# Banded attention with split values: four mixing matmuls a unit in place of six, the halves of the product added outside TensorE

## The chip, the cores and the metric

One core of a Trainium2 chip runs the whole program in one launch. The metric is the device time of a run in microseconds (us), the median of several runs. Beside it stands one execution taken by the hardware profiler: its rows give start and duration of the instructions on TensorE (PE; its weight loads are PEld), VectorE (DVE), ScalarE (ACT), GpSimd (POOL) and SyncE (SP).

## The reference, cut to what matters

The program is two blocks on a sequence of 1024 positions of width 1024, in fp32. The change lies in the last mixer of the second block, a sliding-window attention: 16 query heads of 64 dims, two key/value groups of eight heads each, blocks of 128 queries against a band of 256 keys (the block before and the own one), with a bias, a sink for each head and a mask.

```python
def block_fn(args):
    qn, kn, vn, mn = args
    s = jnp.einsum('bqhgd,bkhd->bhgqk', qn, kn).astype(jnp.float32) + pos_bias
    s = jnp.where(mn[None, None, None], s, NEG_INF)
    m = jnp.maximum(jnp.max(s, axis=-1, keepdims=True), sink)
    p = jnp.exp(s - m)
    p = p / (jnp.sum(p, axis=-1, keepdims=True) + jnp.exp(sink - m))
    return jnp.einsum('bhgqk,bkhd->bqhgd', p.astype(vn.dtype), vn)
```

The last product, probabilities times values, is what the change computes in another way. After it comes `(o * silu(z)) @ w_out`.

## The kernel before, in words

**Split products.** Matmuls of the dense layers run on pairs: an operand is cut into a high part (type fp32r) and a low part (what is left of it), and a product is three matmuls, high x high, high x low, low x high (`products`, lines 591 to 597). One such matmul of 128 rows, 128 output rows and 512 columns is the common instruction of the kernel.

**The attention loop.** The work is cut into 32 units, numbered by group (2), block (8) and quarter (2): unit `u` holds four heads of one block. A unit of the first block of a group has one chunk of 128 keys (units 0, 1, 16, 17), the others have two. Every engine runs `for u in range(32 + 4)` with its own list of steps, written out by hand, and the engines meet on semaphores only. The steps of unit `u` are spread over the turns `u` to `u + 4`:

- TensorE, `scores` (line 932): four fp32 products of queries and keys of unit `u`, counted as eight matmuls by the profile, into two PSUM banks; `gate_step` (lines 911 to 913): three matmuls of another layer, put between; `mix_values` (line 947) for unit `u - 4`; `turn` (line 943): transposes of the probabilities of unit `u - 3`, four for each chunk, into PSUM banks 0 and 1.
- VectorE, `soften` (line 1926): four reductions, one for each head, that add the bias and find the top; `keep_mixed` (line 1938): two copies of the mixed values of unit `u - 4` out of PSUM bank 2 into their places in Q (the queries there are no longer needed); a reciprocal of the sums (line 1969); the low parts of the turned probabilities of unit `u - 3` (line 1976), one for each chunk.
- ScalarE: the high parts of the turned probabilities (line 1421), which wait for the transposes and for the mixing of the unit before, since that reads the same buffer; then four exponentials (line 1427). In four turns it also reads a tile of the gate (line 1414), and at turns 14 and 15 it issues the load of the second group's bias (line 1441).
- GpSimd: it multiplies the exponentials by the reciprocals (line 572), and at some units cuts a weight slab in two (lines 402 and 409).

**The mixing.** Values of both groups lie side by side: `V[0]` holds the high parts and `V[1]` the low parts, each as 128 columns for a block of 128 keys, 64 for either group (line 200). A mixing matmul takes such a 128-column block as weights, so that the 128 output rows are the 64 dims of both groups, of which `keep_mixed` reads those of the unit's own group. Three matmuls a chunk go into PSUM bank 2. They wait for all low parts of the unit and for `o_read`, which says that bank 2 has been read.

**Before the loop** TensorE transposes the values, ScalarE makes their high parts (line 1406) and VectorE their low parts (line 1909), 512 columns at a time; TensorE waits for `v_split` (line 893) after another tile of matmuls. Behind the loop the attention output is gated and goes through the last projection.

The functions that the change touches, and what calls them:

Of the kernel before, what the change touches and what calls it, by code (L numbers as in the profile page):

```python
# [19 lines left out]
HEADS, HD = 16, 64  # L20
BLOCK = 128
# [107 lines left out]
def build(nc, x_in, vec_in, slab_in, ada_in, c_in, rel_in, sink_in, row_scratch, skew_scratch, out):  # L129
# [3 lines left out]
    with root:  # L133
# [3 lines left out]
        def sem(name):  # L137
            return root.enter_context(nc.semaphore(name))
# [49 lines left out]
        with ExitStack() as s:  # L188
            Q = sb(s, "q_then_o", [P, KT, S])
            KD = [sb(s, f"keys{n}", [P, S]) for n in range(2)]  # L190
            with ExitStack() as s2:
# [55 lines left out]
            sem(n) for n in ("scored", "top_done", "exp_done", "inv_done", "normed", "turned",  # L247
                             "turned_hi", "turned_split", "mixed", "o_read"))
        sink_negated, sink_set, az_ready = sem("sink_negated"), sem("sink_set"), sem("az_ready")
        az_done, ay_hi, ay_lo, out_done = sem("az_done"), sem("ay_hi"), sem("ay_lo"), sem("out_done")  # L250

        def hs(half):
# [52 lines left out]
        def piece(n, m):  # L305

            if (n, m) in POOL_LOWS:
                at = HALF * (pool_lows(n, m) % 2)
                if n in (KV, ATT):
                    return PB[3][:, :, :].rearrange("p a b -> p (a b)")[:, 4 + at:4 + at + HALF]  # L310
                return (UB[3] if n == MIX else T[1])[:, 16 + at:16 + at + HALF]
            return bank[6 + m % 2]

        def stat_bank(n, half):

# [274 lines left out]
        def _(pe):  # L590
# [299 lines left out]
                if b % 4 == 3:  # L890
                    last.then_inc(v_turned, 1)
            query_pair(3, (0,))
            pe.wait_ge(v_split, 2)

            def second_gate(j):

# [21 lines left out]
            def quad(u):  # L918
                group, rest = divmod(u, 16)
                blk, quarter = divmod(rest, 2)  # L920
                return group, blk, 4 * group + 2 * quarter
# [24 lines left out]

            def mix_values(u):

                _, blk, _ = quad(u)
                pe.wait_ge(turned_split, chunks(u + 1))  # L950
                if u >= 1:
                    pe.wait_ge(o_read, u)
                terms = []
                for chunk in range(1 if blk == 0 else 0, 2):
                    b = blk - 1 + chunk
                    terms.append((V[0][:, b, :], V[1][:, b, :], PT[0][:, chunk, :], PT[1][:, chunk, :]))
                products(bank[2], terms).then_inc(mixed, 1)


            for u in range(32 + 4):  # L960
# [67 lines left out]
        def _(act):  # L1028
# [374 lines left out]
                        weight_his(ATT_SLAB + 6 + j // 2, ATT_SLAB + 7 + j // 2)  # L1403
            for n in range(2):
                act.wait_ge(v_turned, n + 1)
                nc.scalar.copy(WH[0][:, 512 * n:512 * n + 512], bank[4 + n]).then_inc(v_hi, 1)


            for u in range(32 + 4):
                if u < 4:  # L1410
                    read_tile(Q_TILE + 12 + u, Q[:, 6 + u // 2, hs(u % 2)], scale=HD ** -0.5)
                if u in (7, 15, 23, 31):
                    n = (7, 15, 23, 31).index(u)
                    read_tile((Z_TILE + n, 3), ZR[n // 2][:, hs(n % 2)])
                if 3 <= u < 35:
                    w = u - 3
                    for chunk in range(first_chunk(w), 2):
                        act.wait_ge(turned, chunks(w, chunk + 1))
                        if w:
                            act.wait_ge(mixed, w)  # L1420
                        nc.scalar.copy(PT[0][:, chunk, :], bank[chunk]).then_inc(turned_hi, 1)
                if u < 32:
                    lo = BLOCK if (u % 16) // 2 == 0 else 0
# [56 lines left out]
        def _(dve):  # L1480
# [423 lines left out]


            for n in range(2):
                dve.wait_ge(v_hi, n + 1)
                cols = slice(512 * n, 512 * n + 512)
                nc.vector.tensor_tensor(WL[0][:, cols], bank[4 + n], WH[0][:, cols].bitcast(f32), ALU.subtract
                                        ).then_inc(v_split, 1)  # L1910

            def soften(u):
                group, rest = divmod(u, 16)
# [15 lines left out]
                                                   accum_out=neg_top[:, r, pos:pos + 1]).then_inc(top_done, 1)  # L1929

            def keep_mixed(w):
                group, rest = divmod(w, 16)
                blk, quarter = divmod(rest, 2)
                tile = 4 * group + 2 * quarter
                dve.wait_ge(mixed, w + 1)
                for side in range(2):
                    src = bank[2][HD * group:HD * group + HD, 2 * BLOCK * side:2 * BLOCK * side + 2 * BLOCK]
                    ins = nc.vector.tensor_copy(Q[HD * side:HD * side + HD, tile:tile + 2, BLOCK * blk:BLOCK * blk + BLOCK],
                                                src.rearrange("p (a b) -> p a b", a=2))
                ins.then_inc(o_read, 1)  # L1940

            def gated(n):
# [16 lines left out]
            for u in range(32 + 4):  # L1959
                if u < 32:  # L1960
                    soften(u)
                if u == 35:
                    gated_lo(0)
                if u >= 4:
                    keep_mixed(u - 4)
                if 1 <= u < 33:
                    r = (u - 1) % 4
                    dve.wait_ge(exp_done, u)
                    nc.vector.reciprocal(total[:, r, :], total[:, r, :]).then_inc(inv_done, 1)
                if u == 33:  # L1970
                    gated(0)
                if 3 <= u < 35:
                    w = u - 3
                    for chunk in range(first_chunk(w), 2):
                        dve.wait_ge(turned_hi, chunks(w, chunk + 1))
                        nc.vector.tensor_tensor(PT[1][:, chunk, :], bank[chunk], PT[0][:, chunk, :].bitcast(f32),
                                                ALU.subtract).then_inc(turned_split, 1)
# [114 lines left out]
```

## Time and profile before

| | us |
|---|---|
| median of 3 runs (2089.43 to 2089.9) | 2089.77 |
| the profiled execution's own time | 2088.51 |
| its span, from the first to the last instruction | 2086.8 |
| TensorE busy | 2064.3 |
| VectorE busy | 1231.7 |
| ScalarE busy | 650.7 |
| GpSimd busy | 748.9 |

The span is shorter than the execution's own time, since that holds the start and the end of the program too. Busy times are over the whole program; the attention loop lies between about 1771 and 1940 us of the span. Matmuls overlap in the pipeline: a matmul with a duration of 0.39 us starts 0.23 us after the one before. So the distance between starts is the time that one takes, and the duration is how long its result takes to arrive. On the other engines, too, an instruction can start before the end of the one before.

### The profile page before, as it was taken

The page shows a single profiled execution, that of the slowest core. Times are in us where ns is not written, and L with a number is a line of the kernel's source. Part 1 is how long each engine was busy: PE and PEld are TensorE (multiplying, and loading weights), DVE is VectorE, ACT ScalarE, POOL GpSimd, SP SyncE. Part 2 cuts the span into 40 slices and gives each one's busy share as a digit, 9 for nine tenths or more (in the row PEclk, how much of TensorE's full clock was granted, in tenths as well). Part 3 has the DMA queues.
Part 4 walks back from the last instruction along what each step waited for, and adds up shares of the span by engine and source line. Part 5 has one row for each costly group of instructions (what it writes and reads, how often), then busy time and mean ns, then how long its engine had stood idle before and what let it go on. Part 6 is the DMA issues. An engine that isn't in the chain of part 4 may idle for free.

```text
span 2086.8 us, 24768 instructions
## 1 busy us (share of the span) xinstructions
PE 2064.3 (99%) x9344; PEld 1694.1 (81%) x9344; DVE 1231.7 (59%) x1698; ACT 650.7 (31%) x1089; POOL 748.9 (36%) x441
## 2 busy tenths in 40 slices
PE   8999999999999999999999999999999999999998
PEld 7888888888888888888878888888888878777886
DVE  7999776555644456445676453453463570697565
ACT  7323345221122211222254122122121261676112
POOL 4555626222221222212276122122131462565623
PEclk9999999999999999999999999999999999999999
DMA  4231112322133222332112121121121120010202
GB/s 154 72 111 41 41 51 91 121 101 97 63 111 111 101 85 76 109 112 101 41 41 61 38 64 41 41 60 40 40 61 41 41 71 31 21 42 21 71 11 81
DMA packets 44749, 141.26 MB, mean 68 GB/s; under 512 B 5616, under 2 KB 9856, under 8 KB 44672
## 3 DMA queue, kind: packets, MB, share of 16 engines
q1 hardware_dynamic: 31632, 100.68, 15.1%
q10 hardware_dynamic: 13040, 39.54, 5.2%
q8 instruction: 51, 0.84, 0.2%
q14 instruction: 26, 0.21, 0.0%
HBM read 135.98 MB, written 7.36 MB: 69 GB/s over the span
## 4 chain that ended last, share of the span: by engine, by line
PE 80%; DVE 12%; POOL 4%; ACT 2%; issue 1%; DMA 0%; POOLq 0%; SPq 0%; ACTq 0%; DVEq 0%
PE psum L594 24%; PE psum L596 24%; PE psum L595 24%; DVE psum L1651 7%; POOL temp L444 2%; PE psum L932 1%; PE psum L943 1%; DVE psum L1504 1%; DVE norm_lo L1517 1%; POOL w_lo L409 1%; PE psum L911 1%; PE psum L661 1%; POOL ada_raw L444 0%; PE psum L663 0%; PE psum L662 0%
## 5 line engine op out<-in xcount | busy, mean ns | idle before, releaser
L409 POOL TENSOR_TENSOR w_lo<-w_raw,w_hi 128x1024 fp32r<-128x1024 f32 x174 | 441.6, 2554 | 972.5 <-ACT w_hi L1036 967.0
L594 PE MATMUL psum<-norm_hi,w_hi 128*128 128x512 f32 x1632 | 636.3, 390 | 0.3 <-ACT temp L1104 0.3
L596 PE MATMUL psum<-norm_hi,w_lo 128*128 128x512 f32 x1632 | 635.0, 389 | 0.0
L595 PE MATMUL psum<-norm_lo,w_hi 128*128 128x512 f32 x1632 | 634.9, 389 | 0.0
L594 PEld LDWEIGHTS psum<-norm_hi,w_hi 128*128 128x128 f32 x1632 | 306.4, 188 | 64.7 <-issue 0.9
L596 PEld LDWEIGHTS psum<-norm_hi,w_lo 128*128 128x128 f32 x1632 | 306.4, 188 | 63.8
L595 PEld LDWEIGHTS psum<-norm_lo,w_hi 128*128 128x128 f32 x1632 | 306.4, 188 | 63.3 <-issue 0.2
L1104 ACT ACTIVATE temp<-psum 128x512 f32<-128x512 f32 x160 | 93.9, 598 | 420.6 <-PE psum L596 393.7
L1567 DVE SCALAR_TENSOR_TENSOR stream<-psum,mods,stream 128x512 f32<-128x512 f32 x160 | 119.7, 750 | 172.5 <-PE psum L596 172.5
L1036 ACT CAST w_hi<-w_raw 128x1024 fp32r<-128x1024 f32 x158 | 159.2, 1047 | 138.8 <-PE psum L596 79.6
L1565 DVE TENSOR_TENSOR stream<-psum,stream 128x512 f32<-128x512 f32 x176 | 118.7, 689 | 83.8 <-PE psum L596 83.6
L1651 DVE SCALAR_TENSOR_TENSOR psum<-glu,vec,psum 128x1024 f32<-128x1024 f32 x116 | 149.6, 1290 | 4.1
L594 PE MATMUL psum<-ffn_y_hi,w_hi 128*128 128x512 f32 x352 | 138.2, 392 | 0.0
L595 PE MATMUL psum<-ffn_y_lo,w_hi 128*128 128x512 f32 x352 | 137.1, 389 | 0.0
L596 PE MATMUL psum<-ffn_y_hi,w_lo 128*128 128x512 f32 x352 | 137.0, 389 | 0.0
L1777 DVE CUSTOM_DVE_ANT_0 ada_raw<-ada_raw,c_act 128x1024 f32<-128x1024 f32 x64 | 117.2, 1889 | 0.0
L1856 DVE TENSOR_TENSOR temp<-temp 128x1024 f32<-128x1024 f32 x40 | 77.8, 1944 | 52.0 <-ACT temp L1104 50.4
L1750 DVE TENSOR_SCALAR psum<-temp,vec 128x1024 f32<-128x1024 f32 x22 | 28.3, 1288 | 134.9 <-ACT temp L1104 134.6
L444 POOL TENSOR_TENSOR temp<-temp 128x512 f32<-128x512 f32 x54 | 70.1, 1299 | 95.7 <-ACT temp L1054 66.9
L594 PE MATMUL psum<-pool_y_hi,w_hi 128*128 128x512 f32 x256 | 99.8, 390 | 0.0
L596 PE MATMUL psum<-pool_y_hi,w_lo 128*128 128x512 f32 x256 | 99.6, 389 | 0.0
L595 PE MATMUL psum<-pool_y_lo,w_hi 128*128 128x512 f32 x256 | 99.6, 389 | 0.0
(214 smaller groups left out, 2974.7 us busy)
## 6 DMA issues: line engine op xcount, KB each, us to landing
w_raw<-in_slabs SPq DMA_DIRECT2D x175, 512.0 KB, 3.5
ada_raw<-in_ada ACTq DMA_DIRECT2D x10, 3072.0 KB, 12.6
stream<-in_x SPq DMA_DIRECT2D x8, 512.0 KB, 9.3
out<-stream SPq DMA_DIRECT2D x8, 512.0 KB, 2.8
skew_scratch<-row_scratch ACTq DMA_DIRECT2D x1, 3072.0 KB, 17.6
ada_raw<-in_ada ACTq DMA_DIRECT2D x1, 2048.0 KB, 7.9
bias<-skew_scratch ACTq DMA_DIRECT2D x4, 512.0 KB, 4.2
c_act<-in_c ACTq DMA_DIRECT2D x1, 512.0 KB, 9.7
```

Source lines behind the costliest of these rows:

```text
L409: nc.gpsimd.tensor_tensor(WL[place][:, :], RAW[at % 2][:, :], WH[place][:, :].bitcast(f32), ALU.subtract).then_inc(slab_ready, 1)
L444: nc.gpsimd.tensor_tensor(dst, squares(n, m - 1) if k == 1 else dst, squares(n, m), ALU.add).then_inc(sum_done, 1)
L594: nc.tensor.matmul(dst, wh, xh, start=n == 0, stop=False)
L595: nc.tensor.matmul(dst, wh, xl, start=False, stop=False)
L596: last = nc.tensor.matmul(dst, wl, xh, start=False, stop=n == len(terms) - 1)
L1036: nc.scalar.copy(WH[place][:, :], RAW[at % 2][:, :]).then_inc(w_hi_done, 1)
L1104: nc.scalar.activation(dst, bank[b], func, scale=scale).then_inc(act_read, 1)
L1565: ins = nc.vector.tensor_tensor(part, src, part, ALU.add)
L1567: ins = nc.vector.scalar_tensor_tensor(part, src, mods[:, gate + e:gate + e + 1], part, ALU.mult, ALU.add)
L1651: step(nc.vector.scalar_tensor_tensor(ACC, window, w, ACC, ALU.mult, ALU.add))
L1777: ins = nc.vector.tensor_tensor_reduce(out=ADA[:, n, :], in0=ADA[:, n, :], in1=c_act[:, :], scale=1.0, scalar=0.0, op0=ALU.mult, op1=ALU.a ...
L1856: step(nc.vector.tensor_tensor(body(T[dst]), body(T[src]), T[src][:, 16 - width:16 - width + S], ALU.add))
```

## The change

High and low parts of one group's values now form one block of 128 columns: `V[group]` has the high part in columns 0 to 63 and the low part in columns 64 to 127. With such a block as weights, a matmul on the high parts of the probabilities gives high x high in output rows 0 to 63 and low x high in rows 64 to 127; a second one on the low parts of the probabilities adds high x low, and low x low, to the same rows. So there are two matmuls a chunk, and the output is the sum of the two halves of the rows. ScalarE copies the lower half (rows 64 to 127) to its place in Q, two instructions of 64x256, and VectorE adds the upper half to it there, two instructions of the same size.

With it the order of steps changes: `mix_values` runs over the high parts of all chunks first and waits for `turned_hi` only, then for `turned_split` chunk by chunk; ScalarE's copies stand ahead of its high parts and wait for `mixed`; VectorE's reciprocal stands ahead of `keep_mixed`; `keep_mixed` waits for `mixed_copied`. The values' high and low parts before the loop are made in four instructions each in place of two.

```diff
--- before.py
+++ after.py
@@ -247,6 +247,7 @@
             sem(n) for n in ("scored", "top_done", "exp_done", "inv_done", "normed", "turned",
                              "turned_hi", "turned_split", "mixed", "o_read"))
         sink_negated, sink_set, az_ready = sem("sink_negated"), sem("sink_set"), sem("az_ready")
+        mixed_copied = sem("mixed_copied")
         az_done, ay_hi, ay_lo, out_done = sem("az_done"), sem("ay_hi"), sem("ay_lo"), sem("out_done")
 
         def hs(half):
@@ -310,6 +311,22 @@
                     return PB[3][:, :, :].rearrange("p a b -> p (a b)")[:, 4 + at:4 + at + HALF]
                 return (UB[3] if n == MIX else T[1])[:, 16 + at:16 + at + HALF]
             return bank[6 + m % 2]
+
+        def values(n, group):
+
+            return bank[4 + n].rearrange("p (b c) -> p b c", b=4)[:, :, HD * group:HD * group + HD]
+
+        def mixed_part(side, part):
+
+            cols = slice(2 * BLOCK * side, 2 * BLOCK * side + 2 * BLOCK)
+            return bank[2][HD * part:HD * part + HD, cols].rearrange("p (a b) -> p a b", a=2)
+
+        def mixed_place(w, side):
+
+            group, rest = divmod(w, 16)
+            blk, quarter = divmod(rest, 2)
+            tile = 4 * group + 2 * quarter
+            return Q[HD * side:HD * side + HD, tile:tile + 2, BLOCK * blk:BLOCK * blk + BLOCK]
 
         def stat_bank(n, half):
 
@@ -890,7 +907,7 @@
                 if b % 4 == 3:
                     last.then_inc(v_turned, 1)
             query_pair(3, (0,))
-            pe.wait_ge(v_split, 2)
+            pe.wait_ge(v_split, 4)
 
             def second_gate(j):
 
@@ -946,15 +963,17 @@
 
             def mix_values(u):
 
-                _, blk, _ = quad(u)
-                pe.wait_ge(turned_split, chunks(u + 1))
+                group, blk, _ = quad(u)
+                pe.wait_ge(turned_hi, chunks(u + 1))
                 if u >= 1:
                     pe.wait_ge(o_read, u)
-                terms = []
-                for chunk in range(1 if blk == 0 else 0, 2):
-                    b = blk - 1 + chunk
-                    terms.append((V[0][:, b, :], V[1][:, b, :], PT[0][:, chunk, :], PT[1][:, chunk, :]))
-                products(bank[2], terms).then_inc(mixed, 1)
+                for part in range(2):
+                    for chunk in range(first_chunk(u), 2):
+                        if part:
+                            pe.wait_ge(turned_split, chunks(u, chunk + 1))
+                        last = nc.tensor.matmul(bank[2], V[group][:, blk - 1 + chunk, :], PT[part][:, chunk, :],
+                                                start=(part, chunk) == (0, first_chunk(u)), stop=(part, chunk) == (1, 1))
+                last.then_inc(mixed, 1)
 
 
             for u in range(32 + 4):
@@ -1403,7 +1422,8 @@
                         weight_his(ATT_SLAB + 6 + j // 2, ATT_SLAB + 7 + j // 2)
             for n in range(2):
                 act.wait_ge(v_turned, n + 1)
-                nc.scalar.copy(WH[0][:, 512 * n:512 * n + 512], bank[4 + n]).then_inc(v_hi, 1)
+                for group in range(2):
+                    nc.scalar.copy(V[group][:, 4 * n:4 * n + 4, 0:HD], values(n, group)).then_inc(v_hi, 1)
 
 
             for u in range(32 + 4):
@@ -1412,12 +1432,15 @@
                 if u in (7, 15, 23, 31):
                     n = (7, 15, 23, 31).index(u)
                     read_tile((Z_TILE + n, 3), ZR[n // 2][:, hs(n % 2)])
+                if u >= 4:
+                    w = u - 4
+                    act.wait_ge(mixed, w + 1)
+                    for side in range(2):
+                        nc.scalar.copy(mixed_place(w, side), mixed_part(side, 1)).then_inc(mixed_copied, 1)
                 if 3 <= u < 35:
                     w = u - 3
                     for chunk in range(first_chunk(w), 2):
                         act.wait_ge(turned, chunks(w, chunk + 1))
-                        if w:
-                            act.wait_ge(mixed, w)
                         nc.scalar.copy(PT[0][:, chunk, :], bank[chunk]).then_inc(turned_hi, 1)
                 if u < 32:
                     lo = BLOCK if (u % 16) // 2 == 0 else 0
@@ -1904,10 +1927,11 @@
 
 
             for n in range(2):
-                dve.wait_ge(v_hi, n + 1)
-                cols = slice(512 * n, 512 * n + 512)
-                nc.vector.tensor_tensor(WL[0][:, cols], bank[4 + n], WH[0][:, cols].bitcast(f32), ALU.subtract
-                                        ).then_inc(v_split, 1)
+                for group in range(2):
+                    dve.wait_ge(v_hi, 2 * n + 2)
+                    nc.vector.tensor_tensor(V[group][:, 4 * n:4 * n + 4, HD:2 * HD], values(n, group),
+                                            V[group][:, 4 * n:4 * n + 4, 0:HD].bitcast(f32), ALU.subtract
+                                            ).then_inc(v_split, 1)
 
             def soften(u):
                 group, rest = divmod(u, 16)
@@ -1929,14 +1953,10 @@
                                                    accum_out=neg_top[:, r, pos:pos + 1]).then_inc(top_done, 1)
 
             def keep_mixed(w):
-                group, rest = divmod(w, 16)
-                blk, quarter = divmod(rest, 2)
-                tile = 4 * group + 2 * quarter
-                dve.wait_ge(mixed, w + 1)
                 for side in range(2):
-                    src = bank[2][HD * group:HD * group + HD, 2 * BLOCK * side:2 * BLOCK * side + 2 * BLOCK]
-                    ins = nc.vector.tensor_copy(Q[HD * side:HD * side + HD, tile:tile + 2, BLOCK * blk:BLOCK * blk + BLOCK],
-                                                src.rearrange("p (a b) -> p a b", a=2))
+                    dve.wait_ge(mixed_copied, 2 * w + side + 1)
+                    dst = mixed_place(w, side)
+                    ins = nc.vector.tensor_tensor(dst, mixed_part(side, 0), dst, ALU.add)
                 ins.then_inc(o_read, 1)
 
             def gated(n):
@@ -1961,12 +1981,12 @@
                     soften(u)
                 if u == 35:
                     gated_lo(0)
-                if u >= 4:
-                    keep_mixed(u - 4)
                 if 1 <= u < 33:
                     r = (u - 1) % 4
                     dve.wait_ge(exp_done, u)
                     nc.vector.reciprocal(total[:, r, :], total[:, r, :]).then_inc(inv_done, 1)
+                if u >= 4:
+                    keep_mixed(u - 4)
                 if u == 33:
                     gated(0)
                 if 3 <= u < 35:
```

## Rows read from the trace of the kernel before

**Rows 1.** The page, part 1: busy us (share of the span) and instructions.

```profile
PE 2064.3 (99%) x9344; PEld 1694.1 (81%) x9344; DVE 1231.7 (59%) x1698; ACT 650.7 (31%) x1089; POOL 748.9 (36%) x441
```

**Rows 2.** Busy time in a stretch: start:end, length, each engine's us, clock, DMA.

```profile
1871.00:1908.80 37.80, 37.80 (x226) 29.11 (x225) 35.26 (x117) 28.38 (x92) 22.73 (x19) 1.00 0.05 15
```

**Rows 3.** Timeline of TensorE, one unit: start us, us, engine, line, operation.

```profile
1879.10 1.03 PE L943 MATMUL psum<-ident,probs 128*128 128x128 f32 x8
...
1881.93 0.39 PE L594 MATMUL psum<-w_hi 128*128 128x512 f32 x1
...
1883.33 1.03 PE L943 MATMUL psum<-ident,probs 128*128 128x128 f32 x8
```

**Rows 4.** Timeline of VectorE, the same unit; in brackets idle time before.

```profile
1879.30 0.87 DVE L1938 COPY q_then_o<-psum 64x256 f32<-64x256 f32 x2 [0.21 <-PE psum L596]
1880.20 0.18 DVE L1969 RECIPROCAL total<-total 128x4 f32<-128x4 f32 x1
1880.40 1.29 DVE L1976 TENSOR_TENSOR w_lo<-psum,w_hi 128x512 fp32r<-128x512 f32 x2
1881.61 0.47 DVE L1926 CUSTOM_DVE_ANT_0 probs<-psum,bias,sinks 128x256 f32<-128x256 f32 x1
...
1883.53 0.87 DVE L1938 COPY q_then_o<-psum 64x256 f32<-64x256 f32 x2 [0.22 <-PE psum L596]
```

**Rows 5.** Timeline of ScalarE, the same unit.

```profile
1879.73 1.07 ACT L1421 CAST w_hi<-psum 128x512 fp32r<-128x512 f32 x2 [1.18 <-PE psum L943]
1880.69 0.52 ACT L1427 ACTIVATE probs<-probs,neg_top 128x257 f32<-128x257 f32 x1
...
1883.96 1.07 ACT L1421 CAST w_hi<-psum 128x512 fp32r<-128x512 f32 x2 [1.18 <-PE psum L943]
```

**Rows 6.** Groups of VectorE by form: count | busy us, mean ns | idle before.

```profile
L1976 DVE TENSOR_TENSOR w_lo<-psum,w_hi 128x512 fp32r<-128x512 f32 x60 | 38.8, 686 | 0.6 <-ACT w_hi L1421 0.2
...
L1938 DVE COPY q_then_o<-psum 64x256 f32<-64x256 f32 x64 | 27.0, 422 | 25.7 <-PE psum L596 25.1
...
L1956 DVE TENSOR_TENSOR att_y_lo<-q_then_o,att_y_hi 128x1024 fp32r<-128x1024 f32 x6 | 14.9, 2514 | 0.0
...
L1956 DVE TENSOR_TENSOR norm_lo<-q_then_o,norm_hi 128x1024 fp32r<-128x1024 f32 x2 | 2.4, 1223 | 0.0
```

**Rows 7.** Timeline of VectorE, unit 3, where no copies stand yet.

```profile
1791.95 0.48 DVE L1926 CUSTOM_DVE_ANT_0 probs<-psum,bias,sinks 128x256 f32<-128x256 f32 x1 [4.94 <-PE psum L932]
...
1793.58 0.17 DVE L1969 RECIPROCAL total<-total 128x4 f32<-128x4 f32 x1
1793.66 0.66 DVE L1976 TENSOR_TENSOR w_lo<-psum,w_hi 128x512 fp32r<-128x512 f32 x1
```

**Rows 8.** Groups of ScalarE by form, the whole span.

```profile
L1364 ACT COPY keys<-psum 64x512 f32<-64x512 f32 x8 | 4.6, 579 | 0.1
...
L1067 ACT ACTIVATE stat_column<-psum,eps 128x4 f32<-128x4 f32 x12 | 3.0, 260 | 6.0 <-PE psum L608 4.6 <-PE psum L1020 1.4
```

**Rows 9.** Timeline of VectorE: copies of units 3, 27 and 31.

```profile
1809.47 0.85 DVE L1938 COPY q_then_o<-psum 64x256 f32<-64x256 f32 x2 [0.94 <-PE psum L596]
...
1908.83 0.87 DVE L1938 COPY q_then_o<-psum 64x256 f32<-64x256 f32 x2 [0.23 <-PE psum L596]
...
1939.68 0.87 DVE L1938 COPY q_then_o<-psum 64x256 f32<-64x256 f32 x2 [3.12 <-PE psum L596]
```

**Rows 10.** Timeline of VectorE: the first reduction of the loop.

```profile
1772.26 0.35 DVE L1926 CUSTOM_DVE_ANT_0 probs<-psum,bias,sinks 128x128 f32<-128x128 f32 x1 [4.70 <-issue]
```

**Rows 11.** Timeline of GpSimd, the unit of rows 3 to 5.

```profile
1880.60 1.90 POOL L572 TENSOR_TENSOR probs<-probs,total 128x1024 f32<-128x1024 f32 x1
```

**Rows 12.** Timeline of all engines: load of the second group's bias, its first use.

```profile
1840.20 0.37 ACTq L1381 DMA_DIRECT2D bias<-skew_scratch  x1
...
1845.51 0.34 DVE L1926 CUSTOM_DVE_ANT_0 probs<-psum,bias,sinks 128x128 f32<-128x128 f32 x1
```

**Rows 13.** The page, part 6: DMA issues, KB each, us to landing.

```profile
bias<-skew_scratch ACTq DMA_DIRECT2D x4, 512.0 KB, 4.2
```

## The prediction

> **What bounds the kernel now.** I read the page first: TensorE is busy for nearly the whole span [rows 1]. An edit that leaves the matmul count alone would have to fill a gap; this one takes matmuls away, so the question is whether the stage they leave can run faster. Next the busy time by stretch: in the second half of the attention loop TensorE works 37.80 of 37.80 us at granted clock 1.00, VectorE 35.26 and ScalarE 28.38 [rows 2]. TensorE bounds this stage, and VectorE stands 7% behind it. So the third view is one unit on each engine. On TensorE a unit lasts from one start of the transposes to the next, 1883.33 - 1879.10 = 4.23 us, with no gap; its six mixing matmuls fill 1881.93 to 1883.33, 0.233 us each [rows 3]. On VectorE the same unit goes: two copies at 1879.30, reciprocal 1880.20, two low parts 1880.40, four score reductions from 1881.61, next copies 1883.53 after a wait of 0.21 us [rows 4]. 4.23 less that wait is 4.02 us of work. On ScalarE the high parts start at 1879.73 and the exponentials end 1.18 us before the next high parts at 1883.96: 3.05 us of work [rows 5].
>
> **What goes.** A unit with two key chunks has six mixing matmuls and keeps four; a unit of a first block (4 of 32) has three and keeps two. 28 x 2 + 4 = 60 matmuls go, 60 x 0.233 = 14.0 us of TensorE. A two-chunk unit would then need 4.23 - 0.47 = 3.76 us there. That is less than VectorE's 4.02, so what VectorE gets sets the gain.
>
> **What VectorE gets.** The two copies become two adds of the same 64x256 size, one operand in PSUM and one in SBUF. No such add is in the trace. The nearest row is the low part, also PSUM and SBUF: 686 ns for 512 columns; the copy takes 422 ns for 256 [rows 6]. Taking 256 columns off the low part at VectorE's pace between these two, (686 - 422)/256 = 1.03 ns a column, gives 422 ns: I price an add like a copy. From below, nothing excludes some overlap of the two adds; from above, an add could be as slow as rows with two SBUF operands (a rival below). The copies don't overlap: two take 0.87 us and the reciprocal starts 0.90 us after the first [rows 4]. The low parts do: two of 686 ns take 1.29. I let the adds behave like the copies, 0.90 us to the first low part, since they alternate output halves in the same way. The Trainium skill, page "VectorE: DVE Perf Modes", section "Two Vector instructions with no wait between them", says that an instruction whose start quadrant differs from the last one's in an input or the output starts only when all earlier ones have finished; by it the second add and the low part behind it are held, and the two adds cost what I take. Without it, two overlapping adds would give a unit about 0.1 us shorter, and TensorE would be the bound.
>
> The reciprocal moves from behind the copies to right behind the score reductions. Where it stands now, it costs 0.20 us [rows 4]. The start of the stage shows it in the new place, in a unit without copies: reductions from 1791.95, reciprocal 1793.58, next instruction 1793.66, so 0.08 us [rows 7]. Bounds 0.08 and 0.20; I take 0.08, the row with the same neighbour ahead. It now waits for the exponentials ahead of the adds; they end 3.7 us into a unit (below), and the reciprocal comes 0.2 us into the next, so no wait.
>
> Sum for VectorE: reductions 1.63 [rows 7], reciprocal 0.08, adds 0.90, low parts 1.21 (1880.40 to 1881.61) = 3.82 us. This is 0.06 above TensorE's 3.76 and is the new period of a two-chunk unit.
>
> **What ScalarE gets.** Two copies of 64x256 from PSUM a unit. Its rows from PSUM are 579 ns at 64x512 and 260 at 128x4 [rows 8]; in proportion 256 columns give 0.42. The two high parts overlap by 0.11 (2 x 0.589 against 1.07) [rows 5], so two copies occupy 0.62 and end 0.73 after their start. With a hand-over of 0.04 ScalarE has 3.05 + 0.66 = 3.71 us a unit: under 3.82, with little room. Four units also read a gate tile (about 0.48 more); ScalarE then ends 0.3 us late, partly absorbed. I set 0.4 us for all four, bounds 0 and 1.5.
>
> **Waits added.** The chain behind a unit's mixing grows by one engine: mixing ends, ScalarE's first copy lands 0.46 us later, the adds end at 1.36, the low parts of the next unit at 2.6, then the last of its mixing matmuls, 0.4: 3.1 us, under 3.82. Queued behind ScalarE's new wait are the high parts; they can start 0.66 us after the end of the mixing, in place of 0.47 (1879.73 against 1879.26, where the copies' 0.04 us hand-over puts the end of mixing). TensorE doesn't stand on that: its mixing now starts on the high parts alone and asks for the low parts chunk by chunk, later than before.
>
> **Edits costed at nothing.** Splitting the values takes four instructions of half size on each of two engines in place of two; VectorE then idles 4.70 us before its first reduction [rows 10], several times the few tenths added. GpSimd's normalising begins 1880.60 and lasts 1.90 [rows 11]; its result is turned one unit after the transposes at 1883.33, near 1887.5, five us of cover against 0.4 us less a unit. The bias of the second group is issued at 1840.20 and asked for at 1845.51 [rows 12]; it lands in 4.2 [rows 13]. That 1.1 us of slack shrinks by the shorter unit and ScalarE's later issue: 0.2 us, bounds 0 and 1. No queue of DMAs is reordered otherwise.
>
> **The sum.** From the copies of unit 3 to those of unit 27 there are 24 periods, 1908.83 - 1809.47 = 99.36 us [rows 9]. After: 24 x 3.82, less the relief of the one-chunk units 16 and 17 on VectorE (one low part of 0.60 less in each, and four reductions 0.13 shorter in each, as 0.35 against 0.48 [rows 10, 4]: 2.24 us) = 89.4. Gain 9.9. Outside it (mixing of units 0 to 3 and 28 to 31, where TensorE has other matmuls to do and the last copies come at 1939.68 [rows 9]) 6 + 8 matmuls go, 14 x 0.233 = 3.3. Together 13.2, less 0.4 and 0.2: 12.6 us. The profiled execution took 2088.51, so 2075.9; the median of the runs stands 1.26 above it, so **2077.2 us**.
>
> **Rivals.**
> *VectorE stays as serial as now.* The reciprocal costs 0.20 in its new place and the add's own wait some hundredths: 4.04 a unit. 24 x 4.04 - 2.2 = 94.8, gain 4.6 + 3.3 = 7.9: 2081.9 us. For it: that is its work today; against it: rows 7. Chance 0.20.
> *ScalarE becomes the bound.* If its copies cost as at 64x512, 0.58 without overlap, a unit takes 3.05 + 1.16 + 0.04 = 4.25. 24 x 4.25, less 1.8 of one-chunk relief (0.48 for the high part, 0.4 for the exponentials, twice) = 100.2; the loss of 0.8 and the 3.3 outside leave 2.5: 2087.3 us, no change. For it: ScalarE has the fewest tenths to spare after the change; against it: its time falls with size in rows 8. Chance 0.10.
> *The adds collide with GpSimd: slower.* Rows with two SBUF operands take 2514 ns while GpSimd works and 1223 when it doesn't [rows 6]. If an add is hit so, each costs 0.42 more, a unit 4.66: 24 x 4.66 - 2.2 = 109.6, a loss of 10.2 less 3.3: 2096.7 us. It decides once a unit exceeds 4.37 us, that is an add above 0.70. Against it: the low part has a PSUM and an SBUF operand like the add, and its mean over 60 is 686 ns while GpSimd is busy in most units. The Trainium skill, page "SBUF — State Buffer", section "Who interferes with whom", says that only a VectorE instruction with two SBUF inputs, or in a two-port mode, contends; by it this rival can't happen. Chance 0.05.
> *The matmuls that go don't shorten TensorE,* because it already waits on something hidden: against rows 2 and 3, which show no gap. 2089.8 us, chance 0.03.
>
> **How the numbers follow.** The forecast has 0.62, with its own range 2074.5 (all 14.0 us and a little of today's stalls) to 2080. With the first rival 0.82 lies between **2074.5 and 2083**, my range. Faster by over 0.2% (4.2 us, about what a measurement of this kernel can tell from no change): forecast, first rival and a part of the ScalarE case, 0.87. Within 0.2%: most of the ScalarE case and the last rival, 0.08. Slower: 0.05.
>
> **What would show it.** Right: in a two-chunk unit VectorE without idle time ahead of the adds, a period near 3.8, adds near 0.42, ScalarE's copies near 0.42, the granted clock still 1.00, TensorE with small gaps that end on a low part. Wrong: a period at 4.0 or more; adds over 0.5; high parts waiting for ScalarE rather than for TensorE; TensorE waiting at the score reductions for the bias; a gain that comes from outside the attention loop.

## The result and the profile after

| | before | after |
|---|---|---|
| median, us | 2089.60 (2089.36 to 2089.9, 4 runs) | 2077.31 (2076.74 to 2077.8, 4 runs) |
| profiled execution's own time, us | 2088.51 | 2077.40 |
| its span, us | 2086.8 | 2075.7 |

The changed kernel is faster: ratio 0.994, 95% interval 0.9928 to 0.9952. The forecast of 2077.2 us lies 0.1 us from the median. The trace says that this is partly luck: the engine that sets the new period is not the one that was forecast, and two errors cancel.

The page after, part 1, has the same columns as [rows 1].

```profile
PE 2053.5 (99%) x9284; PEld 1683.0 (81%) x9284; DVE 1227.0 (59%) x1700; ACT 674.2 (32%) x1155; POOL 748.3 (36%) x441
```

9344 - 9284 = 60 matmuls are gone. 60 x 0.233 would be 14.0 us, TensorE's busy time fell by 10.8 and the span by 11.1. So the matmuls that went did not all come back as time. Where the rest stayed is seen in a stretch of seven two-chunk units (columns as in [rows 2]).

```profile
1872.86:1899.85 26.99, 26.99 (x163) 19.70 (x162) 25.98 (x92) 26.53 (x84) 18.19 (x14) 1.00 0.07 20
```

Before, ScalarE was busy 28.38 of 37.80 us, three quarters [rows 2]. Now it is busy 26.53 of 26.99, VectorE 25.98, and TensorE still shows 26.99 at clock 1.00. Three engines seem full. A busy TensorE is not TensorE at its peak, so one unit has to be read engine by engine. The timeline of ScalarE, one unit from copies to copies (start, duration, engine, line, operation):

```profile
1876.04 0.19 ACT L1450 ACTIVATION_READ_ACCUMULATOR probs<-probs,neg_top 128x1 f32 x1
1876.25 0.76 ACT L1439 COPY q_then_o<-psum 64x256 f32<-64x256 f32 x2
1877.04 1.08 ACT L1444 CAST w_hi<-psum 128x512 fp32r<-128x512 f32 x2
1878.00 0.52 ACT L1450 ACTIVATE probs<-probs,neg_top 128x257 f32<-128x257 f32 x1
...
1880.11 0.76 ACT L1439 COPY q_then_o<-psum 64x256 f32<-64x256 f32 x2
```

No bracket stands behind any row, and the exponentials end 0.02 us before the copies start (1876.04 + 0.19 = 1876.23): ScalarE waits for nobody. The unit is 1880.11 - 1876.25 = 3.86 us: 0.79 from the copies to the high parts, 0.96 from there to the exponentials, 2.11 to the next copies. VectorE in the same unit:

```profile
1876.71 0.81 DVE L1959 TENSOR_TENSOR q_then_o<-psum,q_then_o 64x256 f32<-64x256 f32 x2
1877.66 1.29 DVE L1996 TENSOR_TENSOR w_lo<-psum,w_hi 128x512 fp32r<-128x512 f32 x2
1878.86 0.47 DVE L1950 CUSTOM_DVE_ANT_0 probs<-psum,bias,sinks 128x256 f32<-128x256 f32 x1
...
1880.48 0.18 DVE L1987 RECIPROCAL total<-total 128x4 f32<-128x4 f32 x1
1880.57 0.82 DVE L1959 TENSOR_TENSOR q_then_o<-psum,q_then_o 64x256 f32<-64x256 f32 x2
```

Its gap is small and in one place: the adds end at 1876.71 + 0.81 = 1877.52, the low part starts at 1877.66. ScalarE's first high part, of 0.59, ends at 1877.04 + 0.59 = 1877.63, and the low part follows. (A gap this small gets no bracket.) VectorE's own work fits into 3.76 us (the kernel with one copy, below, shows it without the gap). TensorE in this unit:

```profile
1878.32 0.62 PE L974 MATMUL psum<-w_hi,w_lo 128*128 128x512 f32 x2
1878.78 0.72 PE L974 MATMUL psum<-w_lo 128*128 128x512 f32 x2
1879.34 1.03 PE L960 MATMUL psum<-ident,probs 128*128 128x128 f32 x8
```

The four mixing matmuls take 1879.34 - 1878.32 = 1.02 us instead of 4 x 0.233 = 0.93: the second pair is stretched to 0.72, because the last weight load of the unit waits for the second low part (1877.66 + 1.29 = 1878.95). The waits of TensorE's weight loads from 1870 to 1900 (who waited for whom: us in all, times, longest):

```profile
PEld psum L974 <- DVE w_lo L1996: 2.1, 8, 0.3
```

So a late ScalarE makes the low part late, and that makes TensorE late. The two new kinds of instruction, groups of the whole span (columns as in [rows 6]):

```profile
L1959 DVE TENSOR_TENSOR q_then_o<-psum,q_then_o 64x256 f32<-64x256 f32 x64 | 26.1, 409 | 15.8 <-ACT q_then_o L1439 15.4
L1439 ACT COPY q_then_o<-psum 64x256 f32<-64x256 f32 x64 | 23.6, 368 | 15.4 <-PE psum L974 14.0
```

**Where the time went**, by VectorE's adds of units 0, 3, 10, 11, 18, 27 and 31 (a gate tile is read between 10 and 11; 11 to 18 hold what the one-chunk units relieve); the last row is that of unit 0 before the change:

```profile
1795.45 0.85 DVE L1959 TENSOR_TENSOR q_then_o<-psum,q_then_o 64x256 f32<-64x256 f32 x2
...
1807.92 0.85 DVE L1959 TENSOR_TENSOR q_then_o<-psum,q_then_o 64x256 f32<-64x256 f32 x2 [0.45 <-ACT q_then_o L1439]
...
1834.95 0.82 DVE L1959 TENSOR_TENSOR q_then_o<-psum,q_then_o 64x256 f32<-64x256 f32 x2
1839.24 0.85 DVE L1959 TENSOR_TENSOR q_then_o<-psum,q_then_o 64x256 f32<-64x256 f32 x2 [0.34 <-ACT q_then_o L1439]
...
1864.67 0.81 DVE L1959 TENSOR_TENSOR q_then_o<-psum,q_then_o 64x256 f32<-64x256 f32 x2
...
1900.28 0.85 DVE L1959 TENSOR_TENSOR q_then_o<-psum,q_then_o 64x256 f32<-64x256 f32 x2 [0.34 <-ACT q_then_o L1439]
...
1928.26 0.85 DVE L1959 TENSOR_TENSOR q_then_o<-psum,q_then_o 64x256 f32<-64x256 f32 x2 [2.72 <-ACT q_then_o L1439]
```

```profile
1795.86 0.85 DVE L1938 COPY q_then_o<-psum 64x256 f32<-64x256 f32 x2
```

Units 3 to 27 took 99.36 us [rows 9] and take 1900.28 - 1807.92 = 92.36: 7.0 us gained, where 9.9 were forecast before the allowances for the gate tiles and the bias. Units 0 to 3 go from 13.61 to 12.47, units 27 to 31 from 30.85 [rows 9] to 27.98: 4.0 us. Of these 0.18 are given back ahead of unit 0, where the adds come later behind the mixing than the copies did, and 0.32 behind unit 31. That leaves 10.5 us of the span's 11.1; the other 0.6 is a loop that began earlier (first reduction at 1771.67, against 1772.26 [rows 10]). The last two are scatter: in a repeat of the changed kernel the loop began at 1772.30, and from the adds of unit 31 to the end of the span it took 146.38, against 147.44 here and 147.12 before.

### The profile page after: what moved, and what is told of

Its sections match the earlier page's. It is cut to its first block, busy times and chain, and to the rows that moved or that the text cites. A ratio compares the mean times of both kernels' runs of the same rounds, so it can differ in the third digit from the quotient of the medians.

```text
span 2075.7 us, 24657 instructions
## 1 busy us (share of the span) xinstructions
PE 2053.5 (99%) x9284; PEld 1683.0 (81%) x9284; DVE 1227.0 (59%) x1700; ACT 674.2 (32%) x1155; POOL 748.3 (36%) x441
## 4 chain that ended last, share of the span: by engine, by line
PE 78%; DVE 12%; ACT 4%; POOL 4%; issue 1%; DMA 0%; POOLq 0%; SPq 0%; ACTq 0%; DVEq 0%
PE psum L611 24%; PE psum L613 24%; PE psum L612 24%; DVE psum L1674 7%; POOL temp L461 2%; DVE psum L1527 1%; ACT probs L1450 1%; DVE norm_lo L1540 1%; PE psum L949 1%; PE psum L974 1%; ACT w_hi L1444 1%; POOL w_lo L426 1%; PE psum L960 1%; PE psum L678 1%; PE psum L680 0%
## 6 DMA issues: line engine op xcount, KB each, us to landing
ada_raw<-in_ada ACTq DMA_DIRECT2D x10, 3072.0 KB, 12.3
```

## The experiments

Theory A: ScalarE sets the period, because its two copies cost 0.79 us in place of 0.66. Theory B, that of the prediction: VectorE sets it. Rival C: the gain comes from the new order and the later wait, not from fewer matmuls. Executions of one kernel lie one to three us apart, and in the profiles much of that lies ahead of the loop: the adds of unit 0 come between 1795.1 and 1797.7 us in the runs below. So distances between adds (before the change: copies) of the profiled executions stand beside the medians; the changed kernel and its repeat agree in them to 0.1 us:

| kernel | median, us | ratio to before, interval | units 3 to 27 | units 0 to 31 |
|---|---|---|---|---|
| before | 2089.60 to 2089.77 | | 99.36 | 143.82 |
| changed, again | 2077.28 (2076.6 to 2078.76) | 0.9942, 0.9928 to 0.9955 | 92.29 | 132.74 |
| more work on ScalarE | 2080.14 (2078.83 to 2081.22) | 0.9954, 0.994 to 0.9967 | 93.87 | 134.22 |
| more work on VectorE | 2078.08 (2077.66 to 2079.01) | 0.9945, 0.9931 to 0.9958 | 92.30 | 132.73 |
| one copy | 2075.70 (2075.19 to 2076.4) | 0.9933, 0.9919 to 0.9947 | 89.83 | 130.67 |
| two copies, same rows | 2074.55 (2073.98 to 2075.65) | 0.993, 0.9917 to 0.9944 | 90.04 | 130.73 |
| six matmuls again | 2088.93 (2087.31 to 2089.79) | 0.9995, 0.9985 to 1.0005 | 98.39 | 142.74 |
| reciprocal back | 2078.55 (2077.45 to 2078.87) | 0.9945, 0.9929 to 0.9962 | 92.38 | 132.83 |
| all low parts first | 2081.28 (2080.95 to 2082.91) | 0.9959, 0.9945 to 0.9973 | 95.42 | 136.56 |
| before, reciprocal moved | 2089.04 (2088.02 to 2090.86) | 0.9995, 0.9986 to 1.0005 | 99.17 | 143.51 |

**The changed kernel again,** without an edit, as the measure for the runs beside it.

> The changed kernel once more, as the base of the three others. Both theories: 2077.3 us, within 0.7 us, with a two-chunk unit of 3.86 us in the second half of the attention loop.

2077.28 us; the loop is the same to 0.07 us.

**Which engine sets the period?** One tiny instruction a unit is added on one engine alone; its result is never used. First on ScalarE, behind the exponentials of 24 units:

```diff
+                idle = sb(s2, "idle", [P, 24])
...
                     ins.then_inc(exp_done, 1)
+                    if u >= 8:
+                        nc.scalar.copy(idle[:, u - 8:u - 7], eps[:, 0:1])
```

> One more ScalarE instruction in each of 24 units, a copy of 128x1 behind the exponentials; the shortest ScalarE rows last 0.20 us and overlap their neighbour by 0.1. Theory A (ScalarE sets the period; its copies, high parts and exponentials stand back to back at 3.86 us): each unit grows by the whole 0.10 to 0.20, so 2079.7 to 2082.1 us. Theory B (VectorE sets it, as predicted): its waits ahead of the low parts are caused by other things and the extra disappears in ScalarE's slack or adds at most 0.05 a unit, 2077.3 to 2078.5.

Then on VectorE, between reciprocal and adds of 24 units, into a tile of the same size:

```diff
                     nc.vector.reciprocal(total[:, r, :], total[:, r, :]).then_inc(inv_done, 1)
+                if 8 <= u < 32:
+                    nc.vector.tensor_copy(idle[:, u - 8:u - 7], eps[:, 1:2])
                 if u >= 4:
                     keep_mixed(u - 4)
```

> One more VectorE instruction in each of 24 units, a copy of 128x1 between the reciprocal and the adds, 0.06 to 0.16 us. Theory A (ScalarE sets the period): the 0.13 us for which VectorE waits ahead of the low parts takes it up; 2077.3, at most 2078.3 us. Theory B (VectorE sets it): each unit grows by it, 2078.8 to 2081.2 us.

VectorE with the extra work on ScalarE:

```profile
1874.41 0.85 DVE L1962 TENSOR_TENSOR q_then_o<-psum,q_then_o 64x256 f32<-64x256 f32 x2
1875.41 1.29 DVE L1999 TENSOR_TENSOR w_lo<-psum,w_hi 128x512 fp32r<-128x512 f32 x2 [0.15 <-ACT w_hi L1445]
...
1878.33 0.85 DVE L1962 TENSOR_TENSOR q_then_o<-psum,q_then_o 64x256 f32<-64x256 f32 x2
```

VectorE with the extra work on itself:

```profile
1873.77 0.13 DVE L1990 COPY idle<-eps 128x1 f32<-128x1 f32 x1
1873.81 0.84 DVE L1960 TENSOR_TENSOR q_then_o<-psum,q_then_o 64x256 f32<-64x256 f32 x2
1874.71 1.29 DVE L1999 TENSOR_TENSOR w_lo<-psum,w_hi 128x512 fp32r<-128x512 f32 x2
...
1877.66 0.84 DVE L1960 TENSOR_TENSOR q_then_o<-psum,q_then_o 64x256 f32<-64x256 f32 x2
```

On ScalarE the period goes from 3.86 to 3.92 us, and units 3 to 27 grow by 1.58: 0.066 a unit, between the 0.10 to 0.20 that A had said and the 0.05 at most of B. The median of 2080.14 lies in A's range, but only half of its 2.86 us is seen in the loop (134.22 - 132.74 = 1.48). On VectorE the period stays at 1877.66 - 1873.81 = 3.85 and units 3 to 27 at 92.30: the extra instruction delays the adds by 0.04, which would make 1.0 us in 24 units if VectorE set the period, and is taken out of the gap ahead of the low part (0.95 from adds to low part after the change, 0.90 here). So the loop answers to work on ScalarE and not on VectorE: A holds, with a smaller cost than it gave, and B falls.

**Why is ScalarE so long?** First one copy of 512 columns in place of two of 256. It parks both low outputs in rows 0 to 63 of Q, in places that are free until two units later, for 28 of the 32 units; the adds read them there:

```diff
+        def both_places(w):
+            group, rest = divmod(w, 16)
+            blk, quarter = divmod(rest, 2)
+            tile = 4 * group + 2 * quarter
+            return Q[0:HD, tile:tile + 2, BLOCK * blk:BLOCK * blk + 2 * BLOCK].rearrange("p a (s b) -> p s a b", s=2)
...
-                    for side in range(2):
-                        nc.scalar.copy(mixed_place(w, side), mixed_part(side, 1)).then_inc(mixed_copied, 1)
+                    if w % 16 < 14:
+                        nc.scalar.copy(both_places(w), bank[2][HD:2 * HD, :].rearrange("p (s a b) -> p s a b", s=2, a=2)
+                                       ).then_inc(mixed_copied, 2)
+                    else:
+                        for side in range(2):
+                            nc.scalar.copy(mixed_place(w, side), mixed_part(side, 1)).then_inc(mixed_copied, 1)
...
-                    ins = nc.vector.tensor_tensor(dst, mixed_part(side, 0), dst, ALU.add)
+                    low = both_places(w)[:, side, :, :] if w % 16 < 14 else dst
+                    ins = nc.vector.tensor_tensor(dst, mixed_part(side, 0), low, ALU.add)
```

> ScalarE moves the lower half with one instruction of 64x512 in place of two of 64x256, in 28 of 32 units; the second half of the columns is parked in rows 0 to 63 of a place whose queries are used up, and VectorE adds from there. 0.58 us in place of 0.79 on ScalarE; VectorE and TensorE keep their instructions. Theory A (ScalarE sets the period at 3.86): a unit falls to the next bound, VectorE's 3.80 or TensorE's 3.76, some 20 units x 0.06 to 0.10, so 2075.2 to 2076.2 us, and ScalarE idles 0.1 to 0.2 us a unit. Theory B (VectorE sets it): the unit stays at 3.86 and the time at 2077.3.

ScalarE, the copies of two units:

```profile
1878.38 0.58 ACT L1446 COPY q_then_o<-psum 64x512 f32<-64x512 f32 x1
1878.99 1.08 ACT L1455 CAST w_hi<-psum 128x512 fp32r<-128x512 f32 x2
...
1882.11 0.58 ACT L1446 COPY q_then_o<-psum 64x512 f32<-64x512 f32 x1
```

VectorE in the same run:

```profile
1875.53 0.81 DVE L1971 TENSOR_TENSOR q_then_o<-psum,q_then_o 64x256 f32<-64x256 f32 x2
1876.37 1.29 DVE L2008 TENSOR_TENSOR w_lo<-psum,w_hi 128x512 fp32r<-128x512 f32 x2
...
1879.28 0.81 DVE L1971 TENSOR_TENSOR q_then_o<-psum,q_then_o 64x256 f32<-64x256 f32 x2
```

0.61 us from the copy to the high part instead of 0.79, and the period falls to 3.75: now VectorE has no gap (the low part starts 0.84 after the adds), and the 3.76 that four matmuls leave to TensorE is reached too; which of the two holds this kernel is not told apart. This kernel beats both: 2075.70 against 2077.28, and the ranges don't overlap.

One copy has fewer instructions and more columns, so it doesn't say why two cost 0.79. The next run does. Two copies of 256 columns again, but both write rows 0 to 63 (the edit is shown against the kernel with one copy):

```diff
                     if w % 16 < 14:
-                        nc.scalar.copy(both_places(w), bank[2][HD:2 * HD, :].rearrange("p (s a b) -> p s a b", s=2, a=2)
-                                       ).then_inc(mixed_copied, 2)
+                        for side in range(2):
+                            nc.scalar.copy(both_places(w)[:, side, :, :], mixed_part(side, 1)).then_inc(mixed_copied, 1)
```

> As in the kernel with one copy, the low outputs are parked in rows 0 to 63 of Q, but by two ScalarE copies of 64x256 again (28 of 32 units): both read rows 64 to 127 of PSUM and write rows 0 to 63, so that neither side changes between them. Theory A (ScalarE sets the period, and what keeps its two copies apart is that the second one writes other rows than the first): the second copy starts about 0.28 us after the first in place of 0.38, the high part 0.65 to 0.70 after the first in place of 0.79, ScalarE needs 3.72 to 3.77 a unit, the period falls from 3.86 to 3.76 and the median to between 2075.2 and 2076.6. Rival B (short copies from PSUM stand apart wherever they write): the copies start 0.38 apart, the high part follows at 0.76 to 0.79, the period stays at 3.83 to 3.86 and the median between 2076.6 and 2077.8.

ScalarE:

```profile
1874.33 0.64 ACT L1447 COPY q_then_o<-psum 64x256 f32<-64x256 f32 x2
1874.99 1.07 ACT L1455 CAST w_hi<-psum 128x512 fp32r<-128x512 f32 x2
...
1878.06 0.64 ACT L1447 COPY q_then_o<-psum 64x256 f32<-64x256 f32 x2
1878.73 1.07 ACT L1455 CAST w_hi<-psum 128x512 fp32r<-128x512 f32 x2
```

A copy lasts as long as in the changed kernel (median of 56: 0.369), yet the pair takes 0.64 in place of 0.76: 0.64 - 0.369 = 0.27 between the starts, so the two overlap by 0.10, as the prediction had it. The only difference on ScalarE is the place that the second one writes: rows 0 to 63 like the first, in the next 128 columns of each tile, in place of rows 64 to 127. The high part still waits for the end of the second copy (1874.33 + 0.64 = 1874.97, start 1874.99); it reads PSUM from row 0, the copies from row 64. In the trace A's numbers are met in each place (period 3.75 to 3.78), B's in none. The median, 2074.55, is even below the range given, and 1.15 below the one copy's; but from unit 0 to 31 the two loops take the same (130.73 and 130.67), and this one's unit 0 only comes 0.8 us earlier. They are not told apart.

**Is it the matmuls?** One more mixing matmul for each chunk, ahead of the four and overwritten by them, so that a two-chunk unit has six again:

```diff
+                for chunk in range(first_chunk(u), 2):
+                    nc.tensor.matmul(bank[2], V[group][:, blk - 1 + chunk, :], PT[0][:, chunk, :], start=True, stop=True)
                 for part in range(2):
```

> The changed kernel with one more mixing matmul for each chunk, whose result is overwritten: six a unit again (three where there is one chunk), all else as changed. Theory A (the matmuls taken away are where the time came from; ScalarE is only the next bound): a unit goes back to TensorE's 3.76 + 0.47 = 4.23 us and the time to 2088 to 2090 us. Rival C (the gain came from the order of waits and of steps on ScalarE and VectorE): a unit stays at 3.86 and the time at 2077 to 2079.

2088.93 us. Nearly the whole gain is gone, as A has it, and C falls: everything else of the change together brings about a us (142.74 in the loop against 143.82), which the median can't tell from nothing.

**Is it the reciprocal?** In the changed kernel, moved back behind the adds:

```diff
+                if u >= 4:
+                    keep_mixed(u - 4)
                 if 1 <= u < 33:
...
-                if u >= 4:
-                    keep_mixed(u - 4)
                 if u == 33:
```

> The changed kernel with VectorE's reciprocal behind the adds again, as before the change. As predicted for a loop bound by VectorE: 0.12 us a unit, 24 units, so 2080.2 us. Theory A (ScalarE sets the period and VectorE has 0.13 us to spare ahead of the low parts): 2077.3 to 2078.3 us.

In the kernel before, with the opposite edit:

> The kernel before with only VectorE's reciprocal moved ahead of its two copies. TensorE works without a gap in the two-chunk units there, so nothing is to be had: 2089.6 us, within 0.7. If VectorE's order alone gave part of the gain, up to 24 x 0.12 = 2.9 us less.

VectorE of the changed kernel with the reciprocal back:

```profile
1874.16 0.85 DVE L1959 TENSOR_TENSOR q_then_o<-psum,q_then_o 64x256 f32<-64x256 f32 x2
1875.04 0.18 DVE L1989 RECIPROCAL total<-total 128x4 f32<-128x4 f32 x1
1875.16 1.29 DVE L1996 TENSOR_TENSOR w_lo<-psum,w_hi 128x512 fp32r<-128x512 f32 x2
...
1878.02 0.85 DVE L1959 TENSOR_TENSOR q_then_o<-psum,q_then_o 64x256 f32<-64x256 f32 x2
```

Neither moves anything: the period is 1878.02 - 1874.16 = 3.86, units 3 to 27 take 92.38. The median is 0.25 above the range that A gave, but the loop is not longer; the difference lies ahead of it (unit 0 at 1796.79, against 1796.08 in the repeat). The reciprocal falls into the gap that VectorE has anyway while ScalarE is late. In the kernel before, the opposite edit leaves the loop at 143.51, against 143.82. The prediction gave the new place 24 x 0.12 = 2.9 us of its sum; behind ScalarE's period it is worth nothing.

**Is it the later wait for the low parts?** The mixing waits for all low parts at its start, as before the change:

```diff
-                pe.wait_ge(turned_hi, chunks(u + 1))
+                pe.wait_ge(turned_split, chunks(u + 1))
...
-                        if part:
-                            pe.wait_ge(turned_split, chunks(u, chunk + 1))
```

> The changed kernel with the mixing waiting for all low parts of the unit at its start, as before the change, in place of chunk by chunk. The low parts end 0.63 us after the mixing starts now, so the end of the mixing moves by some 0.6 us. Theory A: ScalarE's copies wait 0.6 us less than that for the mixing already (it ends 0.6 us before they start), so a unit grows only to the ring end of mixing, copies 0.79, high part 0.59, low parts 1.29, mixing 1.1, hand-overs 0.1 = 3.9 us; 2077.5 to 2079.5 us. Rival C (the relaxed wait carries the gain): 0.6 us for each of 24 units, 2090 us or more.

It costs more than A said and far less than C said: 2081.28, period 3.98. A ring of waits shows in the trace. ScalarE's copies and the high parts behind them:

```profile
1877.00 0.76 ACT L1437 COPY q_then_o<-psum 64x256 f32<-64x256 f32 x2
...
1880.98 0.76 ACT L1437 COPY q_then_o<-psum 64x256 f32<-64x256 f32 x2 [0.15 <-PE psum L972]
1881.77 1.07 ACT L1442 CAST w_hi<-psum 128x512 fp32r<-128x512 f32 x2
```

VectorE's low parts, which follow the first high part:

```profile
1882.39 1.29 DVE L1994 TENSOR_TENSOR w_lo<-psum,w_hi 128x512 fp32r<-128x512 f32 x2 [0.16 <-ACT w_hi L1442]
```

TensorE's mixing, which follows the low parts:

```profile
1883.73 0.73 PE L972 MATMUL psum<-w_hi,w_lo 128*128 128x512 f32 x2
1884.31 0.62 PE L972 MATMUL psum<-w_lo 128*128 128x512 f32 x2
```

Copies to high parts 0.79, to the low parts 0.62, low parts 1.29 and a hand-over of 0.05, mixing until its last result 1884.93 - 1883.73 = 1.20, next copies 0.03 later: 3.98, the period. Unit follows unit through all three engines, since the copies stand ahead of the high parts in ScalarE's order. What was expected of this run had the ring at 3.9, with 1.1 for a mixing that takes 1.20; the prediction had not worked it out. It makes the chunk-by-chunk wait worth 136.56 - 132.74 = 3.8 us of the loop: a part of the change that the prediction named and gave no price. So C is right in part: the gain comes from the matmuls, but a third of it is had only with the later wait.

## Why the prediction was right or wrong

**Right:** TensorE's need. Four matmuls leave 3.76 us, and both kernels with a faster ScalarE run at that, though VectorE's own work takes as long there. Taking the matmuls away is where the gain comes from (six matmuls again). **Right:** the price of an add. 0.409 us on average against 0.422, the pair 0.81 to 0.85, none of the slowness of two SBUF operands, with GpSimd busy 18.19 of 26.99 us. The sum behind it proves nothing, though: its slope was taken from the copy, so 256 columns had to come out at the copy's 422 ns. **Right:** the reciprocal's 0.08 us in its new place (0.09, from 1880.48 to 1880.57), though it buys nothing there. **Right:** what was costed at nothing ahead of the loop; the split values end well before the first reduction, and the bias is not waited for.

**Wrong: "two copies occupy 0.62", in the part on ScalarE.** The step carried the overlap of the two high parts, which start at the same rows, over to two copies that don't. It is a mis-sized term: 0.62 + 0.04 from copies to high part measured 0.79. With 0.96 + 2.11 behind it ScalarE needs 3.86, not 3.71, and so it, not VectorE with 3.82, sets the period. VectorE's sum was too high besides: from adds to low part it needs 0.84 (one copy), not 0.90, which makes 3.76. Of the signs that the prediction listed for being wrong, one is there: the high parts wait behind ScalarE's own copies and no longer for TensorE. The rival with ScalarE as the bound named the right engine at too high a price: 4.25, from 0.58 a copy without overlap, where the lack of overlap was right and one copy takes 0.368.

The trace of before could have told. ScalarE's key copies there, of 64 rows between instructions of 128 rows:

```profile
1687.01 0.57 ACT L1364 COPY keys<-psum 64x512 f32<-64x512 f32 x1
1687.48 0.69 ACT L1076 ACTIVATE norm_hi<-psum,mods 128x512 fp32r<-128x512 f32 x1
1688.19 0.58 ACT L1364 COPY keys<-psum 64x512 f32<-64x512 f32 x1
1688.78 0.72 ACT L1076 ACTIVATE norm_hi<-probs,mods 128x512 fp32r<-128x512 f32 x1
1689.53 0.58 ACT L1364 COPY keys<-psum 64x512 f32<-64x512 f32 x1
1690.12 0.69 ACT L1076 ACTIVATE norm_hi<-psum,mods 128x512 fp32r<-128x512 f32 x1
```

The first copy reads and writes from row 0, and the next instruction starts 0.10 before its end. The second one writes from row 64: it starts 0.02 after the end of its neighbour, and the next starts 0.01 after its own. The third one reads from row 64 and writes from row 0, and it stands apart in the same way: 0.03 behind its neighbour, and the next 0.01 behind it. The Trainium skill, page "VectorE: DVE Perf Modes", section "Two Vector instructions with no wait between them", states for VectorE that an instruction is held until the earlier ones are done when its start quadrant (the group of 32 rows in which it starts) changes; the prediction used it for the adds, where the trace agrees (0.81 for two of 0.409). The prediction did not ask whether ScalarE behaves likewise.

**The sum inside, term by term.** Forecast with allowances: 24 x 3.82 - 2.24 + 0.4 + 0.2 = 90.0 us for units 3 to 27; measured 92.36. The period takes 24 x 0.035 = 0.8 of the difference. The gate tiles cost 0.43 in each of three turns (4.29 from 1834.95 to 1839.24, against 3.86) and 0.06 in each of two units behind such turns, 1.4 us where 0.4 was allowed: 1.0 more. A ScalarE that is full can absorb nothing. The one-chunk units give 7 x 3.86 less 1864.67 - 1839.24, that is 1.6 in place of 2.24: 0.7 less. The bias costs nothing: 0.2 back. Together 2.3.

**Why the number came out all the same.** Outside these units the gain was 3.5, forecast 3.3. In the profiled pair the whole gain is 11.1 us, where the sum had 12.6; the prediction then added 1.26, since the profiled execution of before stood so far below its median. That of after stands at its median (2077.40 and 2077.31), so by medians the gain is 12.3. The 1.5 us that the sum had too much are made good by the 1.26 that depends on which execution was profiled. That the gain is some 12 us and comes from the matmuls was understood; that the forecast lies within 0.1 us is chance. Where all of the medians' 12.3 lies stays open: the loop from unit 0 to unit 31 is 143.82 - 132.81 = 11.0 us shorter in the profiled pair, and the scatter of the traces ahead of it and behind it is as large as the rest.

## What to carry to other kernels

When work moves to an engine that had time to spare, price it by rows with the same neighbours, start rows included, and not by size alone: whether two instructions overlap is a term of its own, and here it decided which engine bounds. After a cut on the bounding engine, add up a full unit for each of the others; when they come out within about 0.1 us of each other, as 3.71, 3.76 and 3.82 did, any of them may be the bound, and all slack that was used to hide small extras is gone. Compare distances inside the loop as well as medians: in two executions of the changed kernel they agreed to 0.1 us, where its executions lay up to two us apart.

## What the runs showed of the hardware that was not expected

In these traces ScalarE's instructions overlap their neighbours by 0.10 us where the start rows stay the same, and do not where they change. With the same length of 0.369 us a copy, two copies from PSUM rows 64 to 127 took 0.64 us when both wrote from row 0 and 0.76 when the second wrote from row 64. There the output alone was changed. That other input rows alone do the same is read from rows and was not tried by itself: the high part behind those copies writes from row 0 like them, reads from row 0 and starts 0.02 after their end, and the third key copy above shows it too. Four matmuls that start on a wait took 1.20 us to their last result (1883.73 to 1884.93 above), where a unit in a full stream needs 0.93 for them; in a ring of waits it is the 1.20 that counts.
